# A ring of eight places instead of sixteen for a decoder layer's streamed weights

## What was changed

The ring has eight places instead of sixteen. All that is written with `RAW` follows: the ring's tile, the place of each piece, the last place in which the halo columns of x lie, the semaphores of the places, and the two waits on `w_used` ahead of a load. The loads, their order, their sizes and the bound on what is on its way (`IN_FLIGHT`) stay.

```diff
@@ -93,7 +93,7 @@
     SUM_END = [END["e", n] for n in range(len(SEGMENTS))]
     GU_END = [END["gu", c] for c in range(FF_CHUNKS)]
-    RAW = 16
+    RAW = 8
     LOADS = loads_of(STREAM)
```

## The computation

```python
D_MODEL, SEQ, DEPTH = 2048, 512, 1           # N_HEADS 32, N_KV 4, HEAD_DIM 64
D_FF = 256 * math.ceil(8 * D_MODEL / (3 * 256))   # 5632
...
def swa_sink_attention(x, w_in, sinks, w_out):
    q, k, v = jnp.split(x @ w_in, [Q_DIM, Q_DIM + KV_DIM], axis=-1)
...
    s = jnp.where(valid[None, :, None, None], s - slopes * dist, -jnp.inf)
    m = jnp.maximum(s.max(-1, keepdims=True), sink)
    p = jnp.exp(s - m)
    p = p / (p.sum(-1, keepdims=True) + jnp.exp(sink - m))
    o = jnp.einsum('bnkgqs,bnskd->bnqkgd', p.astype(vb.dtype), vb)
    return o.reshape(B, S, Q_DIM) @ w_out
...
        x = layer_norm(DEEPNORM_ALPHA * x + y, ln_g[i, 0], ln_b[i, 0])
        x = layer_norm(DEEPNORM_ALPHA * x + swiglu_ffn(x, ffn_w_gate_up[i], ffn_w_down[i]), ln_g[i, 1], ln_b[i, 1])
```

## The kernel as it stood

| | before |
|---|---|
| time, median of 3 | 532.94 us (532.91 to 533.77) |
| profiled execution | 533.88 us |
| its span (slowest core, 5) | 532.1 us; all cores 528.7 to 532.1 |
| PE busy | 394.0 us (74%) |
| transfers | 336 GB/s over the span, 344 from 20 to 60 us |
| chain that ended last | DMA 96%, PE 1%, DVE 1% |

### Profiler output for the unedited kernel

The page is one execution under the profiler, slowest core; times in us unless marked ns, Lnnn a source line. Parts: engine busy times, 40 slices in busy tenths (PEclk is TensorE's granted clock), DMA queues, the critical chain, the costliest instruction groups (busy, mean ns, idle before and its releaser), DMA issues.

```text
span 532.1 us, 4188 instructions; the slowest of 8 cores (528.7 to 532.1 us)
## 1 busy us (share of the span) xinstructions
PE 394.0 (74%) x1824; PEld 146.0 (27%) x1824; DVE 35.8 (7%) x115; ACT 32.2 (6%) x81; POOL 23.8 (4%) x42
## 2 busy tenths in 40 slices
PE   5799989976788685786767677666767675686765
PEld 1343434522222331321312223212213122132221
DVE  2001223104000000000000000000000000000003
ACT  0000223300010000000000000000000000000010
POOL 6820000000000000000000000000000000000000
PEclk9999999998988989978898979899888989998999
DMA  8999999999999999999999999999999999999994
GB/s 247 331 344 342 345 347 336 344 347 344 344 339 349 342 341 352 337 346 342 344 341 347 345 342 344 336 345 347 349 340 347 340 350 329 347 341 355 340 337 145
DMA packets 13993, 178.66 MB, mean 336 GB/s; under 512 B 1556, under 2 KB 1812, under 8 KB 3096
## 3 DMA queue, kind: packets, MB, share of 16 engines
q1 hardware_dynamic: 13824, 178.32, 97.5%
q10 hardware_dynamic: 152, 0.08, 0.1%
HBM read 177.87 MB, written 0.52 MB: 335 GB/s over the span
## 4 chain that ended last, share of the span: by engine, by line
DMA 96%; PE 1%; DVE 1%; issue 0%; SPq 0%; DVEq 0%
DMA raw<-in_w_rows 96%; PE ps L605 1%; PE ps L617 0%; DVE y_row L551 0%; DVE y_row L538 0%; SPq L281 0%; PE ps L705 0%; DVEq L135 0%; SPq L271 0%; SPq L270 0%; DVE stats L483 0%; DVE meanvar L486 0%; SPq L283 0%; DVE stats L472 0%; DVE rstd L492 0%
## 5 line engine op out<-in xcount | busy, mean ns | idle before, releaser
L595 PE MATMUL ps<-raw,x1t 128*64 128x512 f32 x704 | 187.0, 680 | 80.6 <-DMA raw<-in_w_rows 79.8
L595 PEld LDWEIGHTS ps<-raw,x1t 128*64 128x64 f32 x704 | 55.6, 154 | 204.5 <-issue 116.5
L605 PE MATMUL ps<-raw,hm 128*64 128x384 f32 (+2 forms) x480 | 78.6, 470 | 31.1 <-DMA raw<-in_w_rows 31.0
L605 PEld LDWEIGHTS ps<-raw,hm 128*64 128x64 f32 x480 | 33.2, 140 | 82.0 <-issue 63.4
L605 PE MATMUL ps<-raw,o_cols 128*64 128x512 f32 x128 | 30.0, 599 | 4.1 <-DMA raw<-in_w_rows 4.1
L516 DVE TENSOR_TENSOR hm<-sg,ps 128x256 f32<-128x256 f32 x11 | 4.6, 422 | 371.0 <-ACT sg L379 371.0
L595 PE MATMUL ps<-raw,head 128*64 128x512 f32 x128 | 29.4, 598 | 0.0
L372 ACT ACTIVATE gu_rows<-ps 128x512 f32<-128x512 f32 x11 | 6.6, 597 | 327.7 <-PE ps L595 327.7
L312 POOL TENSOR_SCALAR bias<-head 64x192 f32<-64x192 f32 x32 | 21.9, 685 | 6.2 <-DMA head<-in_head 3.6
L580 PE MATMUL ps<-raw 128*128 128x512 f32 x32 | 16.6, 668 | 5.5 <-DMA raw<-in_w_rows 5.5
L605 PEld LDWEIGHTS ps<-raw,o_cols 128*64 128x64 f32 x128 | 8.9, 136 | 20.3 <-issue 16.9
(11 more groups left out here) (77 smaller groups left out, 106.1 us busy)
## 6 DMA issues: line engine op xcount, KB each, us to landing
raw<-in_w_rows SPq DMA_DIRECT2D x80, 2048.0 KB, 12.1
raw<-in_w_rows SPq DMA_DIRECT2D x4, 1024.0 KB, 10.8
raw<-in_w_rows SPq DMA_DIRECT2D x4, 512.0 KB, 11.5
raw<-in_w_rows SPq DMA_DIRECT2D x2, 768.0 KB, 12.0
raw<-in_x_halo SPq DMA_DIRECT2D x1, 1024.0 KB, 8.7
head<-in_head SPq DMA_DIRECT2D x1, 632.0 KB, 5.6
raw<-in_w_rows SPq DMA_DIRECT2D x2, 256.0 KB, 11.7
out_rows<-y_row SPq DMA_DIRECT2D x1, 256.0 KB, 2.1
```

The costliest lines, as they stand in the source:

```text
L595: step = nc.tensor.matmul(ps[half(h), bank, :], lhs(piece.part, b), slot[:, columns(2 * b + h)], start=first, stop=last)
L605: step = nc.tensor.matmul(ps[half(h), bank, 0:width], lhs, slot[:, cols], start=first, stop=last)
```

## A guess before measuring

The weight stream, with transfer engines always full, was taken to set the end; load 3's wait for the key/value pieces makes it 13.9 us late, so 532.9 + 13.9 = 546.8 us, range 544.5 to 549.5.

## Measured

Slower: a run takes 3.0% more time than it did.

| | before | eight places |
|---|---|---|
| time, median of 4 | 533.24 us (532.91 to 533.77) | 549.11 us (548.45 to 549.36) |
| ratio | | 1.0295, 95% interval 1.0283 to 1.0307 |
| span, slowest core | 532.1 us | 547.1 us (core 6) |
| mean transfer rate over the span | 336 GB/s | 327 GB/s |
| bytes moved | 178.66 MB | 178.66 MB |

The account below looks back on a forecast made before the run.

Parts of the forecast that it names:

- Which wait: Weight ring: load 3 (pieces 6 and 7), issued at about 22.9 us before, now waits for the key/value end at 40.86.
- That it is all lost: Weight stream after load 3: 13.9 us late and can't catch up, since the transfers run full until the end.
- No second stop: Attention and first norm: no further stop; about 6 us to spare at piece 17, 13.2 against 18.3 us around the norm.
- The size: Load 3 lands near 49.0 us instead of 35.1: 1.4 us fixed, 0.5 restarting, 6.1 data; 13.9 us late.
- The pause on the transfer engines: Transfer queue before load 3: load 2 lands at 28.97 us, then nothing is in flight for 12 us.
- The capacity: Eight places after load 3: a place is free if TensorE is at most two landings (12.2 us) behind; no second stop.

Follow-up runs that it names:

- the group of four kernels: Sixteen places with a wait added at load 3, ten places, twelve places, eight with halo in its own tile, run beside the kernel before: 551.99, 546.7, 540.26, 540.34 us.

## Review

### Why the prediction was right, and one term too small

The main cause. Before the change the transfer engines were never idle, and the weight stream set the end; TensorE was 18 us behind at 40.9 us and the ring hid it. The halo columns of x lie in the ring's last place. With eight places that is the place of the fourth load (its two pieces are the seventh and eighth of the stream), which so had to wait for TensorE to end the key/value pieces; the transfer engines moved 6 GB/s from 27 to 41 us, where they had moved 344. The stream can't regain what it misses. With all sixteen places and only that wait added to the fourth load the kernel was 3.2% slower, no less than with the change (2.95%, in another comparison); with eight places and the halo in a tile of its own it was 1.0% slower; with eight places and a key/value stage that leaves out 12 of its 16 halo products 0.7%. So about two thirds of the loss come from where the halo lies, and one third is what eight places cost without it.

Point by point:

- *Which wait.* The prediction named the fourth load, waiting for the key/value end at 40.86 us. The trace shows its issue at 40.87 us, and one wait of the queue, 18.8 us long, on the last key/value matmuls. Right.
- *That it is all lost.* The stream was to stay late by what it missed. From 60 to 500 us the transfer share was 0.99 to 1.00 in both kernels, and the added time in each variant was within about 1 us of the transfer time missing between 24 and 54 us on the slowest core, but for the kernel with sixteen places and the added wait (17.1 against 15.0; 14.1 to 18.6 by core). Counted in bytes the changed kernel missed 17.1 us there and was 15.9 slower. Right within these bounds.
- *No second stop.* The margins were put at about 6 us in the attention and 5 us around the first norm (13.2 of 18.3 us). Measured after the change: the last piece that the attention holds up was used by 88.6 us, and the load that needs its place could not go before 94.7 in any case; around the norm 137.45 to 147.88 + 4.0 = 14.4 us, of 18.3. All later waits of the queue for TensorE sum to 1.1 us. Right.
- *The size.* The forecast was 13.9 us, measured were 15.9. The term that was too small is what the fourth load takes beyond its data when it starts into an empty queue. The sum gave that load 8.1 us from its issue at 40.86 to its landing near 49.0: 6.1 us of data, 1.4 us of fixed part from a 256 KB store, and 0.5 us for restarting, which no row showed. On the slowest core TensorE could use it 9.86 us after its issue, so 3.8 us came on top of the data and not 1.9; with that the sum is about 15.7 us. On four of the eight cores the load did land in 7.1 to 8.0 us, as the sum had it; on the other four it took 9.5 to 10.1 us, and these set the time.
- *The pause on the transfer engines.* The sum had nothing in flight for 12 us, from the landing of the third load at 28.97 us on. The engines ran dry earlier: their share was 0.84 from 24 to 27 us and 0.02 from 27 to 41, so by the shares the work ended at 24 + 3 x 0.84 + 14 x 0.02 = 26.8 us, 1.3 us before that load's landing on this core (28.1). In the kernel before, the next load fills that time. At the other end the share of 0.74 from 41 to 45 us leaves 1.0 us missing, so the engines were full again at 42.0. That is 15.2 us, against the missing time read off directly, 15.3 us (30 x 0.51).
- The Trainium skill, "DMA: Bandwidth & Descriptors", section "Why a DMA increments its semaphore by 16 and not by 1", says that a transfer is spread over up to 16 engines that finish independently, and that only the full count of 16 means that all has landed. The trace agrees in kind: the mean share falls off (0.84, then 0.02 from 27 us) while the landing, the last of the engines, is at 28.1 us.
- *The capacity.* The prediction gave it no cost of its own, and with the halo in the ring the halo's wait covers it. Once the halo has a tile of its own, eight places still hold back the sixth load until the last two key/value pieces are used. That is the 1.0% that stays, the same as with twelve places (1.1%), where the halo's wait falls on the same load.

Left open: why the first load after the pause takes 7.1 to 8.0 us on one core of each neighbouring pair (0 and 1, 2 and 3, 4 and 5, 6 and 7) and 9.5 to 10.1 us on the other. In every pair the slower one is the core that issued the load later, each by the time of its own trace, and so it is in all four pairs of the traces of the six other kernels and repeats with a pause. On core 4 the first bytes came 1.0 us after the issue at 39.2 us, on core 0, issued at 41.7, 2.3 us after it. That two neighbours share something that the earlier one fills is a guess; no run set them apart. The slowest core sets the time, so this spread is in the result.

### What to carry to other kernels

In a ring, look not only at the number of places but at what each place is waited for: something else that is parked in one of them turns a ring of N places, for that one load, into one that waits for the parked data's last use. With a tile of its own the halo and eight places took nine places' worth of SBUF in all and cost 1.0%; in a ring of twelve it cost as much (1.1%). When a stream that never pauses is made to pause, count the loss from where the engines run dry, here 1.3 us before the last load landed, to the first bytes after the next issue. The length of the window times one minus the transfer share gives it in one number (15.3 us here, for 15.9 added), and the same from the bytes (17.1) bounds it from the other side.

### What the runs showed of the hardware

- In the group of four kernels the key/value stage ran at a lower clock on several cores: 0.81 granted from 29 to 40 us (core 1 of the kernel with ten places, and also cores 0, 2 and 3), after 1.00 from 17 to 24 us and with TensorE busy without a pause. This lies between the two levels of 1.2 and 2.4 GHz. The block of eight 128x512 matmuls took 4.42 us there and 3.63 us at 1.00, so the stage ended at 43.2 in place of 40.9 us. Core 5 of that kernel had 0.93 from 29 to 43 us. In the traces of the kernel before, of the changed kernel and of its repeat on another chip, the same stage had 1.00 on all eight cores, with TensorE as busy. The Trainium skill, "TensorE: Matmul & The Clock Gate", section "Seeing it yourself", tells of a peak-current limiter that takes a whole die to 13/16 of the clock (81.2%) when at least three of its cores run dense matmuls. The 0.81 on all of cores 0 to 3 agrees with that; the 1.00 of the other three traces does not, and by these the limit does not come each time that all cores run this stage. What decides it is not shown. The forecasts for that group, made with 40.9 us, came out 1 to 2 us too small.
- In the changed kernel TensorE waited 4.70 us for the fourth load and then had a granted clock of 0.50 from 50 to 54 us, which is the lower level, 1.2 GHz: that load's 16 matmuls took 6.01 us, those of a later load 3.65. It cost nothing, as the weight stream set the end.
- The kernel before took 533.24, 534.92 and 544.3 us in the three comparisons, the last two on different chips, so that only ratios within one compare: 1.0295 and 1.0286 for the change.
